# Regrouping the value products of attention and moving the query and key transposes

## The edit

For each head, the list puts the products of the context and of keys 0 and 1 behind the third score of the next head (`RUN = 2`), and the other three behind all its scores, with a modulation chunk ahead of the last one. The queries of the next head, and its keys where they change, are turned between scores of the head in front. The sums are moved by entries of their own ("Y"): those of the context behind the first group, in columns of bank 6 that the latent sums of that half don't use. `PT` gets two more buffers (four in all, from space of `W_lo`). Heads 7 and 11, whose probabilities are turned with no scores beside them, go through `at_once`; there VectorE copies two of the six turned blocks.

```diff
--- before.py
+++ after.py
@@ -168,6 +168,8 @@
     return at
 
 
+
+RUN = 2
 PV_AT = value_counts()
 PV_N = PV_AT[-1]
 
@@ -187,39 +189,42 @@
         mla += [("T", ("MV", i - 1))] if i >= 1 else []
     chunks, two = list(chunks), len(chunks) // HEADS + bool(len(chunks) % HEADS)
     assert two == 2
-    late = []
+
+    def at_once(h):
+
+        t, v = probs(h)
+        return (t[:1] + ([("MOVE",)] if h == HEADS - 1 else []) + t[1:4] + v[:RUN + 1] + [("Y", h, TT)] + t[4:]
+                + ([("SEL",)] if h == HEADS - 1 else []) + v[RUN + 1:] + [("Y", h, QT)])
     for h in range(HEADS):
-        t, v = probs(h - 1) if h else ([], [])
-        if h == 8:
-            order += t[:1] + late + t[1:2]
-            for x in range(2, len(t)):
-                order += v[x - 2:x - 1] + t[x:x + 1]
-            order += v[-2:]
-            t, v, late = [], [], []
-        if h == 0 or kv_of(h) != kv_of(h - 1):
-            order += [("T", ("K", kv_of(h), 0)), ("T", ("K", kv_of(h), 1))]
-        order += late + [("T", ("Q", h, 0)), ("T", ("Q", h, 1))]
-        if h == 3:
-            order.append(("PREP", 1))
-        todo = [chunks.pop(0) for _ in range(1 + (len(chunks) > HEADS - h if h % 3 == 0 else len(chunks) >= 2 * (HEADS - h)))]
-        order += [("ADA", todo[0])] + t[:1]
+        t, v = probs(h - 1) if h not in (0, 8) else ([], [])
+        todo = [("ADA", chunks.pop(0)) for _ in range(
+            1 + (len(chunks) > HEADS - h if h % 3 == 0 else len(chunks) >= 2 * (HEADS - h)))]
+        k = [("T", ("K", kv_of(h), 0)), ("T", ("K", kv_of(h), 1))]
+        if h == 0:
+            order += k + [("T", ("Q", h, 0)), ("T", ("Q", h, 1))]
+        elif h == 8:
+            order += at_once(h - 1) + k + [("T", ("Q", h, 0)), ("T", ("Q", h, 1))]
+
+        nq = [("T", ("Q", h + 1, x)) for x in range(2)] if h + 1 not in (8, HEADS) else []
+        nk = [("T", ("K", kv_of(h + 1), x)) for x in range(2)] if nq and kv_of(h + 1) != kv_of(h) else []
+        if h in (0, 8):
+            nq, tail = [], nq
+        else:
+            tail = []
+        between = [nq[:1], nq[1:], v[:RUN + 1] + ([("Y", h - 1, TT)] if t else []) + todo[:-1] + nk[:1]
+                   + ([("PREP", 1)] if h == 2 else []), nk[1:], tail]
+        order += t[:1]
         for q in range(NQ):
             order.append(("S", h, q))
-            order += t[q + 1:q + 2] + v[q:q + 1]
+            order += t[q + 1:q + 2] + between[q]
             if h == 7:
                 order += mla[3 * q:3 * q + 3]
-            if q == 3 and len(todo) > 1:
-                order.append(("ADA", todo[1]))
-        late = v[5:]
         if h == 7:
             order += mla[15:] + [("PREP", 2)]
-    t, v = probs(HEADS - 1)
-    order += late + t[:1] + [("MOVE",)] + t[1:2]
-    for x in range(2, len(t)):
-        order += v[x - 2:x - 1] + t[x:x + 1]
-        if x == 3:
-            order.append(("SEL",))
-    order += v[-2:]
+        order += v[RUN + 1:-1] + todo[-1:] + v[-1:]
+        if t:
+            order.append(("Y", h - 1, QT))
+    order += at_once(HEADS - 1)
     assert not chunks
     return order
 
@@ -238,7 +243,8 @@
 
 def by_scalar(key):
 
-    return key[0] == "P"
+
+    return key[0] == "P" and not (key[1] in (7, HEADS - 1) and key[2] in (1, 3))
 
 
 class Chain:
@@ -287,7 +293,8 @@
         sb("W_hi_1_to_3", [P, 3 * RMAX - 512])
         TAP = sb("TAP", [P, 2, 4 * HD])
         TBP = sb("TBP", [P, 2, 4 * HD])
-        sb("W_lo_1_to_3", [P, 3 * RMAX])
+        PT_more = sb("PT_more", [P, 2, NLAT])
+        sb("W_lo_2_to_3", [P, 2 * RMAX])
         K = sb("K", [P, K_N])
         VT = sb("VT", [P, DEPTH, 72 + 132])
         MOD = sb("MOD", [P, 48, 2])
@@ -472,11 +479,16 @@
                 return PR[:, h % 2, c0:c0 + P * (1 + hi - lo)]
             return PR[:, h % 2, c0:c0 + P + NLAT].rearrange("p (b n) -> p b n", n=HALFK)
 
+        def turned(i):
+
+            return PT[:, i % 4, :] if i % 4 < 2 else PT_more[:, i % 4 - 2, :]
+
         def y_parts(k, r0):
 
 
+
             if k == TT:
-                return [(r0, 0, CTX0, CTX0 + P)]
+                return [(r0, QHALF - 4 * r0, CTX0, CTX0 + P)]
             return [(HD * x, QHALF * x, QHALF * x, QHALF * (x + 1)) for x in range(2)]
 
         def values_done(eng, l, i):
@@ -495,10 +507,10 @@
             if kind == "P":
                 _, h, k = key
                 i = 6 * h + P_SEQ.index(k)
-                if i >= 2:
-                    values_done(eng, l, i - 2)
+                if i >= 4:
+                    values_done(eng, l, i - 4)
                 c0, c1 = (0, P) if k == TT else (P * queries(h, k)[0], P * queries(h, k)[1])
-                copy(PT[:, i % 2, c0:c1], bank[:, c0:c1]).then_inc(done, 1)
+                copy(turned(i)[:, c0:c1], bank[:, c0:c1]).then_inc(done, 1)
             elif kind == "Q":
                 _, h, part = key
                 if h >= 2:
@@ -982,7 +994,7 @@
                             exponentials(*waiting)
                         waiting = e[1:]
                         continue
-                    if e[0] == "T" and e[1][0] == "P" and waiting and waiting[0] == e[1][1]:
+                    if e[0] == "T" and e[1][0] == "P" and waiting and (waiting[0] == e[1][1] or waiting[1] == QT):
                         exponentials(*waiting)
                         waiting = None
                     if e[0] == "T" and by_scalar(e[1]):
@@ -996,13 +1008,13 @@
                     elif e == ("V", HEADS - 1, 0):
                         item(l, NPROJ)
                         item(l, NPROJ + 1)
-                    elif e[0] == "V" and e[2] in (TT, QT):
+                    elif e[0] == "Y":
                         h, k = e[1:]
                         i, r0, tile = 6 * h + P_SEQ.index(k), HD * (h % 2), YTILE[h // 4] + h % 4 // 2
-                        values_done(act, l, i)
+                        values_done(act, l, i if k == QT else i + RUN)
                         for p0, b0, c0, c1 in y_parts(k, r0):
                             copy(H_hi[r0:r0 + HD, tile, c0:c1], PS[p0:p0 + HD, 6, b0:b0 + c1 - c0]).then_inc(y_hi, 1)
-                    if waiting and (e[0] == "V" or e[0] == "MOVE"):
+                    if waiting and (e[0] in ("V", "ADA", "MOVE") or e[0] == "T" and e[1][0] == "P"):
                         exponentials(*waiting)
                         waiting = None
 
@@ -1395,17 +1407,19 @@
                         i, r0 = 6 * h + P_SEQ.index(k), HD * (h % 2)
                         m_ = FILL_AT[("P", h, k)]
                         pe.wait_ge(tr_ev[m_ % 2], l * NEV[m_ % 2] + (m_ // 2 + 1))
-                        yi = 3 * h + (k != TT)
-                        if k in (TT, 0) and yi:
-                            pe.wait_ge(y_lo, l * (3 * HEADS) + yi)
+                        if k == TT and h:
+                            pe.wait_ge(y_lo, l * (3 * HEADS) + 3 * h)
+                        elif k == RUN:
+                            pe.wait_ge(y_lo, l * (3 * HEADS) + 3 * h + 1)
                         kv = kv_of(h) - 4 if h >= 8 else kv_of(h) % 2
                         tile = {TT: QT, 0: PAST}.get(k, k - 1)
                         c0, c1 = (0, P) if k == TT else (P * queries(h, k)[0], P * queries(h, k)[1])
                         if h == 8 and k == TT:
                             all_moved(pe, l, "MV")
                         for x, a0, a1 in value_parts(h, k):
-                            mm(PS[HD * x:HD * (x + 1), 6, a0:a1], v_ap(h // 4, kv, tile), PT[:, i % 2, a0:a1],
-                               k in (TT, 0), k in (TT, QT)).then_inc(pv_mm[x], 1)
+                            b0 = y_parts(k, HD * x)[0][1] if k == TT else a0
+                            mm(PS[HD * x:HD * (x + 1), 6, b0:b0 + a1 - a0], v_ap(h // 4, kv, tile),
+                               turned(i)[:, a0:a1], k in (TT, 0), k in (TT, QT)).then_inc(pv_mm[x], 1)
                     elif e[0] == "ADA":
                         if e[1] == ATT_ADA[l][0] and l + 1 < DEPTH:
                             pe.wait_ge(v_ev, l + 2)
@@ -1887,11 +1901,11 @@
                         if waiting:
                             normalise_probs(*waiting)
                         waiting = e[1:]
-                        if e[2] == QT:
-                            normalise_probs(*waiting)
-                            waiting = None
                         continue
                     if e[0] == "T" and e[1][0] == "P" and waiting and waiting[0] == e[1][1]:
+                        normalise_probs(*waiting)
+                        waiting = None
+                    if e[0] in ("V", "ADA") and waiting:
                         normalise_probs(*waiting)
                         waiting = None
                     if e[0] == "T" and not by_scalar(e[1]):
```

## What the kernel has to compute

```python
def layer(x, cond, lp, cache=None, ropes=None):
    ...
    h = rmsnorm(x, lp['norm1']) * (1 + sc1) + sh1
    proj = h @ lp['w_in']
    ...
        y_b = blocked_attention((q_mla_rot, q_mla_raw), (k_l, k_x), (v_l, v_x), MLA_SCALE)
        y_c = blocked_attention((group_heads(axial_rope(qc, rope64), GQA_KV_HEADS), group_heads(qc, GQA_KV_HEADS)),
                                (axial_rope(kc, rope64), kc_x), (vc, vc_x), ATTN_SCALE)
        y_d = windowed_attention(group_heads(axial_rope(qd, rope64), SWA_KV_HEADS), axial_rope(kd, rope64), vd,
                                 group_heads(qd, SWA_KV_HEADS), kd_x, vd_x, lp['swa_sink'], ATTN_SCALE)
    ...
    y = jnp.concatenate([y_a, y_b, y_c, y_d], axis=-1) @ lp['w_out']
    x = x + g1 * y
    h = rmsnorm(x, lp['norm2']) * (1 + sc2) + sh2
    u = conv3(h @ lp['w_up'], lp['conv_ff'])
    ua, ub = jnp.split(u, 2, axis=-1)
    x = x + g2 * ((jax.nn.silu(ua) * ub) @ lp['w_down'])
    return x, new
```

## The kernel as it stood

| what | value |
|---|---|
| median of three runs | 1796.93 us (1794.86 to 1798.79) |
| the profiled execution's own time | 1798.32 us |
| its span | 1796.5 us |
| TensorE (PE) busy | 1711.8 us, 95% |
| its weight loads (PEld) busy | 1538.0 us, 86% |
| VectorE (DVE) busy | 1115.4 us, 62% |
| ScalarE (ACT) busy | 625.7 us, 35% |
| GpSimd (POOL) busy | 149.6 us, 8% |
| PE's share of the chain that ended last | 85% |

### Profiler output for the unedited kernel

The page is one execution under the profiler, slowest core; times in us unless marked ns, Lnnn a source line. Parts: engine busy times, 40 slices in busy tenths (PEclk is TensorE's granted clock), DMA queues, the critical chain, the costliest instruction groups (busy, mean ns, idle before and its releaser), DMA issues.

```text
span 1796.5 us, 30074 instructions
## 1 busy us (share of the span) xinstructions
PE 1711.8 (95%) x11625; PEld 1538.0 (86%) x11625; DVE 1115.4 (62%) x2279; ACT 625.7 (35%) x1257; POOL 149.6 (8%) x152
## 2 busy tenths in 40 slices
PE   6999998899999999999989989989999999999997
PEld 4998564579999999999989955546999999999997
DVE  5475665656766566666773856656576665655675
ACT  3322553443422322222242236446243222223223
POOL 1350201020000000000005302011000000000000
PEclk8999999999999999999999999999999999999998
DMA  8321442441222222222212223212222222222211
GB/s 323 107 83 45 140 142 71 139 144 48 65 77 70 81 70 70 82 70 80 78 47 75 87 88 108 72 47 94 83 80 85 71 70 82 70 71 81 71 59 59
DMA packets 182294, 156.53 MB, mean 87 GB/s; under 512 B 7824, under 2 KB 167092, under 8 KB 182196
## 3 DMA queue, kind: packets, MB, share of 16 engines
q1 hardware_dynamic: 182196, 155.19, 27.9%
HBM read 151.86 MB, written 3.31 MB: 86 GB/s over the span
## 4 chain that ended last, share of the span: by engine, by line
PE 85%; DVE 7%; ACT 3%; DMA 2%; issue 2%; POOL 1%; SPq 0%; DVEq 0%; ACTq 0%
PE PS L1134 81%; PE PS L1138 4%; DVE H_lo L1662 1%; DMA RW<-in_w_ada_dram 1%; POOL SS L790 1%; DMA XIN<-in_w_ada_dram 1%; DVE H_lo L1911 1%; DVE QTR L1601 1%; DVE X L1711 1%; DMA XIN<-in_x_prompt_dram 0%; DVE ST L1862 0%; ACT H_hi L809 0%; ACT PT L809 0%; DVE XN_b L1649 0%; DVE KTR L1601 0%
## 5 line engine op out<-in xcount | busy, mean ns | idle before, releaser
L1134 PE MATMUL PS<-H_hi,W_lo 128*128 128x384 f32 (+1 forms) x1728 | 417.4, 310 | 0.0
L1134 PE MATMUL PS<-H_lo,W_hi 128*128 128x384 f32 (+1 forms) x1728 | 417.2, 310 | 0.0
L1134 PE MATMUL PS<-H_hi,W_hi 128*128 128x384 f32 (+1 forms) x1728 | 417.1, 310 | 0.0
L1134 PEld LDWEIGHTS PS<-H_hi,W_lo 128*128 128x128 f32 x1728 | 276.2, 189 | 0.0
L1134 PEld LDWEIGHTS PS<-H_lo,W_hi 128*128 128x128 f32 x1728 | 276.1, 189 | 0.0
L1134 PEld LDWEIGHTS PS<-H_hi,W_hi 128*128 128x128 f32 x1728 | 275.3, 189 | 0.8 <-issue 0.8
L809 ACT ACTIVATE W_hi<-RW 128x1024 fp32r<-128x1024 f32 (+1 forms) x176 | 183.7, 1049 | 178.7 <-PE PS L1134 161.1
L1980 DVE TENSOR_SCALAR CF<-U,VT 128x644 f32<-128x644 f32 x88 | 49.0, 557 | 268.6 <-ACT U L809 268.4
L1134 PE MATMUL PS<-G_hi,W_hi 128*128 128x384 f32 (+1 forms) x704 | 171.7, 310 | 0.0
L1134 PE MATMUL PS<-G_lo,W_hi 128*128 128x384 f32 (+1 forms) x704 | 171.4, 310 | 0.0
L1134 PE MATMUL PS<-G_hi,W_lo 128*128 128x384 f32 (+1 forms) x704 | 170.5, 308 | 0.0
(11 more groups left out here) (174 smaller groups left out, 2434.5 us busy)
## 6 DMA issues: line engine op xcount, KB each, us to landing
RW<-in_w_up_dram SPq DMA_DIRECT2D x88, 512.0 KB, 3.8
RW<-in_w_ada_dram SPq DMA_DIRECT2D x80, 512.0 KB, 4.2
RW<-in_w_down_dram SPq DMA_DIRECT2D x44, 512.0 KB, 3.5
RW<-in_w_in_dram SPq DMA_DIRECT2D x28, 512.0 KB, 4.0
RW<-in_w_out_dram SPq DMA_DIRECT2D x16, 512.0 KB, 3.5
AW<-in_w_ada_dram SPq DMA_DIRECT2D x11, 512.0 KB, 11.7
RW<-in_w_in_dram SPq DMA_DIRECT2D x8, 352.0 KB, 3.2
XIN<-in_w_ada_dram SPq DMA_DIRECT2D x5, 512.0 KB, 13.4
```

Of the source, the lines that this page charges most:

```text
L1134: return nc.tensor.matmul(out, lhsT, rhs, start=start, stop=stop, skip_group_check=True)
```

## On the chip

The kernel now needs 1.7% less time.

The changed kernel takes 1766.05 us (median of 4 runs, 1765.41 to 1768.38) against 1797.86 us before in the same comparison: 31.8 us less, ratio 0.9827, 95% interval 0.9813 to 0.9841. The time predicted was 1772 us.

A forecast was written before the change was run, and what follows sets the result against it. The prediction took TensorE to set the pace in attention, with ScalarE and VectorE slack. Fewer visits (-23 us), fewer waits (-10) and new waits (+8) made -25 us, so 1772 us, range 1756 to 1788.

The forecast's parts named there:

- A visit in and out: In attention, TensorE going from full-width work to 64-column value products and back: about 0.24 us of fixed cost each time.
- 96 visits, about 23 us: Grouping value products in attention: six visits a head become two groups, 48 fewer a layer, saving about 23 us on TensorE.
- 10 us of waits back at the head change: Queries and keys leave the head change: waits on KTR, QTR and the sums give back 10 us over both layers.
- 8 us to new waits: In attention, closer scores wait for exponentials and back-to-back value products may not hide every weight load: some 8 us lost.
- the sum: Attention's terms added up: -23 us for visits, -10 us for waits, +8 us for new waits, or -25 us.
- The chunks next to value products are worth little more: In attention, the adaLN chunks also move next to value products; this was put at little more gain, with no figure.
- The rival: Attention scores wait for exponentials, groups for last copied probabilities: 36 us eats the 33 us, 1800 us; chance of slower 0.07.

## Review

### Why the prediction was right, and where its steps were off

The main cause of the 31.8 us is that TensorE, which sets the pace of attention, changes half as often between full-width scores and transposes, 64-column value products and 32-column modulation chunks: 163 changes in the two layers' lists in place of 332, while queries and keys turned ahead of time keep the head change, where one head's work gives way to the next head's, from taking that gain back as waits. The first half was measured alone: 80 more changes in the changed kernel, with the same work, cost 7.3 us, uncertain by some us, and value products one by one, 122 more changes, cost 14.1 us with no more named waits (35.9 us in both). At 0.09 to 0.12 us each the 169 removed are worth an estimated 15 to 20 us, half to two thirds of the gain. The second half shows when it is undone: the same groups with queries and keys at the old head change took 1789.2 us, 23.1 us more than the changed kernel, with 49.7 us of named waits.

- "A visit in and out", from full-width work to value products and back, "costs about 0.24 us": this was read from starts of matmuls in the trace of before. It holds: 0.235 us a visit with products one by one, 0.18 us over the whole kernel when each group was split once, 0.30 us in an undisturbed head of that run (2.07 us from scores to chunk in place of 1.77, no wait named). The Trainium skill, page "TensorEngine Tiling (Array Packing)", section "Tiling Modes" (Key Properties), says that changing the tiling mode, not just the tile, drains TensorE. The trace agrees that such a change takes time: scores followed by transposes take 0.22 us to the next start, the same scores followed by a value product 0.31 us. Not all of a visit's price is the change: in windowed heads two products in a row share time (0.80 us for a pair, 0.58 us for one, as the last section shows), which standing alone gives up. By these times and the lists that is an estimated 1.8 us, eight times 0.22 us, in each of the two runs that undid or split the groups.
- "96 visits, about 23 us" was somewhat high. The lists show 169 changes fewer, as many as about 85 visits in and out, worth 15 to 20 us.
- "10 us of waits back at the head change" was about right as a size: the waits for KTR, QTR and the low sums fell from 21.4 to 11.8 us.
- "8 us to new waits" was about right in size, wrong in place. It was said that scores would wait for exponentials; that wait fell, from 6.1 to 2.9 us. The new waits are those of transposes for normalised probabilities and of products for the copies of theirs, 10.5 us after against 0.6 before. Waits for the modulation's weights fell from 5.1 to 2.0 us, which the sum had not.
- "The chunks next to value products are worth little more" left out what the chunk covers. The chunk ahead of the last product gives the copy of its probabilities time. Without it, and with queries and keys behind all products, those waits were 17.6 us against 5.2, the waits for keys 23.4 against 7.3, and the kernel took 1802.48 us, slower than before with as few changes of shape. The chunk's place was not tried alone. Where queries and keys alone were moved in the kernel before, two chunks came close together and waited 12.2 us for weights, 7 us more than before.
- The sum added the parts as if they were independent. They are not: groups with the old head change bring 7.5 us, queries and keys between scores alone 5.0 us, the whole change 31.8 us.
- The rival, slower because scores and groups wait, did not come about with the change as made. Half of it came with the groups kept and queries and keys behind all products: the waits for copied probabilities, 17.6 us, in a kernel of 1802.48 us. The extra buffers without the new order are no cause: with the old order and the rest of the change kept the kernel took 1814.95 us, 18 us more than before, 11 us of it in waits for the context's sums. The buffers with nothing else changed were not tried.
- The sum missed a term: heads 7 and 11, whose products stand with no scores beside them. Summed over both layers, the block of head 7 fell from 21.9 to 16.0 us, though it took in a chunk and two products more; that of head 11 did not fall. In head 7's block of the first layer TensorE waited 1.93 us for the low sums before, and the stretch behind that wait, 305.7 to 313.6 us, ran at a mean granted clock of 0.57, mostly the 1.2 GHz level; after, there is no such wait and the whole block ran at 1.00. What the clock gives there it takes elsewhere: after, the start of heads 8 and 9 (303 to 320 us) ran at 0.80, in the kernel before (317.6 to 331.6 us) at 1.00. From the kernel before, the wait and the stretch behind it:

```profile
305.72 0.40 PE L1134 MATMUL PS<-PT,PMS 128*64 128x128 f32 x2 [1.93 <-DVE H_lo L1911]
```

```profile
305.70:313.60 7.90, 7.66 (x28) 3.24 (x28) 0.30 (x1) 2.02 (x5) 3.44 (x13) 0.57 0.00 0
```

That the time came out within 6 us of the forecast is in part luck: the visits were put 3 to 8 us too high, and against that stood gains that the sum did not have.

What stays open is an exact split. Changes of shape (15 to 20 us) and named waits (4.9 us) leave 6 to 11 us, of which head 7's block is a part that overlaps with both; that block was not tried alone.

### What to carry to other kernels

Where TensorE alternates between column tilings, count the changes in its order list and measure one as the distance between starts of matmuls, since no wait named it here; grouping the narrow work can be worth that price for every change removed, here 0.09 to 0.12 us. Then look at what each narrow visit was covering: a copy, a key, a weight that lands by DMA; a group needs other work in those places, or the gain turns into waits. Test the parts of such a reordering together as well as alone.

### What was not expected of the hardware

With the groups kept and queries and keys turned behind all products, a wait of 1.35 us for a key's copy was followed by a stretch at a granted clock of 0.50, the 1.2 GHz level, from 258.5 to 261.5 us: five query transposes took 1.33 us, which last 0.76 us at the full 2.4 GHz in the kernel before. In that place a wait cost more than its own length. It does not always: ahead of head 8's scores in the first layer, a wait of 1.36 us and one of 1.02 us were followed by a granted clock of 0.52 in the changed kernel (302.8 to 305 us), and the same two waits, 1.35 and 1.02 us, by 1.00 when value products stood one by one in it (306.5 to 309 us). The changed kernel, though it is faster, has a slightly lower mean clock in attention than the one before: 0.95 and 0.96 against 0.96 and 0.98.

Two value products in a row can cost less than two streams. In a windowed head each of these two has 256 columns for one half of the queries and 128 for the other, the second the other way round; the second product starts 0.28 us behind the first, and the pair takes 0.80 us to the next instruction, where a single such visit took 0.58 us in the kernel before. In a full head, with 256 columns in each half, the pair took 1.02 us (208.95 to 209.97). So the windowed pair saves some 0.22 us beside the changes of shape. From the timeline of the kernel after:

```profile
260.08 0.38 PE L1150 MATMUL PS<-K,PR 128*128 128x128 f32 x2
260.39 0.65 PE L1146 MATMUL PS<-PT,PMS 128*64 128x256 f32 x4
260.67 0.59 PE L1146 MATMUL PS<-PT_more,PMS 128*64 128x256 f32 x4
261.19 0.64 PE L1146 MATMUL PS<-RW,CT 128*32 128x256 f32 x8
```
